# Sliding-window attention: each unit's scores in one piece, two units ahead of its values

### What does this kernel compute?

```python
band = (dist >= 0) & (dist <= WINDOW)               # WINDOW = BLOCK = 128
bias = rel_bias(dist, rel_table)
logits = einsum('nbqkgd,nbskd->nbkgqs', q, kb) * ATTN_SCALE + bias
logits = where(valid, logits, NEG_INF)
p = sink_softmax(logits, sinks)                     # one more column, exp(sink), in the sum
o = einsum('nbkgqs,nbskd->nbqkgd', p, vb)
y = o.reshape(N, S, D_MODEL) @ w_o
```

### What was edited?

A unit's scores are no longer two pieces with a fill between. All four identity matmuls come first, then all four key matmuls, in one piece. They are emitted right behind the values of the unit two before, and the two or three fills of a unit follow in one row. ScalarE's exponentials stay two for each unit, one ahead of the first fill's work and one behind it. The two parts of the sample unit's scores are also emitted in one piece.

```diff
--- before.py
+++ after.py
@@ -65,7 +65,9 @@
 
 
 
-MIX = [("scores", 0, 0), ("scores", 0, 1)]
+MIX = []
+for _n in range(2):
+    MIX += [("scores", _n)] + [(_what, _n, _kb) for _kb in range(2) for _what in ("exp",)]
 
 
 def attention_order():
@@ -92,15 +94,16 @@
 
     limit = len(BETWEEN) - 3
     for n in range(SAMPLE + 1):
+        out.append(("values", n))
+        ahead = n + 2 if n + 2 <= SAMPLE else None
+        if ahead:
+            out += [("scores", ahead), ("exp", ahead, 0)]
         if n < SAMPLE:
-            out.append(("scores", n + 1, 0))
+            out.append(("attn", n))
         fill()
-        if n:
-            out.append(("attn", n - 1))
-        if n < SAMPLE:
-            out.append(("scores", n + 1, 1))
-            fill()
-        out.append(("values", n))
+        if ahead:
+            out.append(("exp", ahead, 1))
+        fill()
 
         if 5 * (n + 1) > 2 * n_fill:
             fill()
@@ -517,24 +520,26 @@
         pe.wait_ge(*at("ident"))
         pe.wait_ge(*at("esr"))
 
-        def scores(n, kb):
-
-            if n:
-                pe.wait_ge(*at("exp", n - 1, kb))
+        def scores(n):
+
             t = TILE_OF[n]
             pe.wait_ge(*at("q_even", t, NCH - 2))
             pe.wait_ge(*at("q_odd", t, NCH - 1))
             i, g = UNITS[n]
             q0, q1 = BLOCKS[i]
-            k0, k1 = BLOCKS[i - 1 + kb]
-            for p in range(2):
-                h0 = 8 * g + 4 * p
-                e.matmul(ps[:, 2 * kb + p, 0:512], lhsT=IDB[:, :], rhs=TB[:, 1 - kb, h0:h0 + 4, :], start=True, stop=False)
-            for p in range(2):
-                rows = slice(64 * p, 64 * p + 64)
-                mm = e.matmul(ps[:, 2 * kb + p, 0:512], lhsT=KP[rows, g, k0:k1], rhs=SB[rows, 4 * g:4 * g + 4, q0:q1],
-                              start=False, stop=True)
-            mm.then_inc(*done("scores", n, kb))
+            for kb in range(2):
+                if n:
+                    pe.wait_ge(*at("exp", n - 1, kb))
+                for p in range(2):
+                    h0 = 8 * g + 4 * p
+                    e.matmul(ps[:, 2 * kb + p, 0:512], lhsT=IDB[:, :], rhs=TB[:, 1 - kb, h0:h0 + 4, :], start=True, stop=False)
+            for kb in range(2):
+                k0, k1 = BLOCKS[i - 1 + kb]
+                for p in range(2):
+                    rows = slice(64 * p, 64 * p + 64)
+                    mm = e.matmul(ps[:, 2 * kb + p, 0:512], lhsT=KP[rows, g, k0:k1], rhs=SB[rows, 4 * g:4 * g + 4, q0:q1],
+                                  start=False, stop=True)
+                mm.then_inc(*done("scores", n, kb))
 
         def sample_scores(part):
 
@@ -621,7 +626,8 @@
                 if a[0] < SAMPLE:
                     scores(*a)
                 else:
-                    sample_scores(a[1])
+                    sample_scores(0)
+                    sample_scores(1)
             elif what == "fill":
                 fill(*a)
             elif what == "values":
@@ -754,7 +760,7 @@
             query(0, m)
         act.wait_ge(*at("own_bf"))
         for what, *a in MIX:
-            if what == "scores":
+            if what == "exp":
                 n, kb = a
                 if n >= 2:
                     act.wait_ge(*at("values", n - 2))
@@ -991,9 +997,7 @@
         for m in range(1, NCH, 2):
             query(0, m)
         for what, *a in MIX:
-            if what == "scores":
-                continue
-            elif what == "fill":
+            if what == "fill":
                 kind, t, m = a
                 if kind == "o":
                     x_add_o(t, m)
```

### What did one profiled run look like?

The page is one execution under the profiler, slowest core; times in us unless marked ns, Lnnn a source line. Parts: engine busy times, 40 slices in busy tenths (PEclk is TensorE's granted clock), DMA queues, the critical chain, the costliest instruction groups (busy, mean ns, idle before and its releaser), DMA issues.

```text
span 1589.9 us, 23168 instructions; the slowest of 8 cores (1585.2 to 1589.9 us)
## 1 busy us (share of the span) xinstructions
PE 1500.7 (94%) x8322; PEld 767.8 (48%) x8322; DVE 643.9 (41%) x1148; ACT 409.7 (26%) x723; POOL 148.5 (9%) x278
## 2 busy tenths in 40 slices
PE   1879999989999999999998999997999999999996
PEld 0334554545555555555555444444555555555553
DVE  1775766842243224322386133435124322421257
ACT  2421111431101110111342666673210011011133
POOL 1000001010000000000001112211000000100000
PEclk9999999999999999999999999999999999999998
DMA  9532216442132223222114877774222212322224
GB/s 199 143 76 64 41 25 63 37 65 33 29 45 34 34 29 45 34 34 33 28 25 68 121 104 108 107 107 74 40 36 38 41 33 30 46 33 40 41 60 173
DMA packets 64144, 96.02 MB, mean 60 GB/s; under 512 B 17154, under 2 KB 34050, under 8 KB 64002
## 3 DMA queue, kind: packets, MB, share of 16 engines
q0 software_dynamic: 47888, 70.99, 31.5%
q1 hardware_dynamic: 16146, 23.54, 4.8%
HBM read 153.22 MB, written 14.30 MB: 105 GB/s over the span
## 4 chain that ended last, share of the span: by engine, by line
PE 90%; DVE 4%; DMA 2%; issue 2%; ACT 1%; SPq 1%; DVEq 0%; ACTq 0%; POOLq 0%
PE ps L429 41%; PE ps L409 23%; PE ps L394 11%; PE ps L503 8%; PE ps L532 2%; DVE H L804 1%; PE ps L535 1%; DMA X<-xT 1%; PE ps L577 1%; PE ps L371 1%; PE ps L582 1%; DMA WR<-wp 1%; PE ps L485 1%; DVE YST L804 1%; SPq L1082 0%
## 5 line engine op out<-in xcount | busy, mean ns | idle before, releaser
L429 PE MATMUL ps<-H,WR 128*128 128x448 bf16 (+1 forms) x3520 | 656.0, 348 | 7.9 <-DVE H L804 7.3
L429 PEld LDWEIGHTS ps<-H,WR 128*128 128x128 bf16 x3520 | 341.3, 97 | 321.4 <-issue 16.5
L409 PE MATMUL ps<-SB,WR 128*128 128x448 bf16 (+1 forms) x2080 | 387.4, 347 | 1.0 <-DMA WR<-wp 1.0
L849 DVE TENSOR_TENSOR SB<-SG,ps 128x448 bf16<-128x448 f32 (+1 forms) x220 | 133.8, 608 | 510.3 <-PE ps L429 508.3
L685 ACT ACTIVATE SG<-ps 128x448 f32<-128x448 f32 (+1 forms) x220 | 117.4, 534 | 722.2 <-PE ps L429 722.2
L409 PEld LDWEIGHTS ps<-SB,WR 128*128 128x128 bf16 x2080 | 200.8, 97 | 184.7 <-issue 1.4
L1071 POOL DMA_DIRECT2D WR<-wp x266 | 140.7, 531 | 1349.0 <-PE ps L429 601.2
L835 DVE TENSOR_TENSOR X<-X,ps 128x448 f32<-128x448 f32 (+1 forms) x280 | 167.3, 609 | 162.9 <-PE ps L409 162.5
L394 PE MATMUL ps<-H,WR 128*128 128x448 bf16 (+1 forms) x960 | 195.5, 362 | 13.7 <-DVE H L804 7.4
L394 PEld LDWEIGHTS ps<-H,WR 128*128 128x128 bf16 x960 | 94.5, 99 | 114.5 <-issue 32.0
L655 ACT ACTIVATE SQ<-X 128x448 bf16<-128x448 f32 (+2 forms) x160 | 84.2, 567 | 137.8 <-DVE X L835 98.4
(11 more groups left out here) (98 smaller groups left out, 541.3 us busy)
## 6 DMA issues: line engine op xcount, KB each, us to landing
WR<-wp POOLq DMA_DIRECT2D x234, 256.0 KB, 4.8
X<-xT SPq DMA_DIRECT2D x4, 1792.0 KB, 27.4
WR<-wp POOLq DMA_DIRECT2D x32, 224.0 KB, 3.9
yT<-YST SPq DMA_DIRECT2D x4, 1792.0 KB, 6.3
Bscr<-REP SPq DMA_DIRECT2D x2, 1536.0 KB, 6.5
X<-xT SPq DMA_DIRECT2D x8, 225.0 KB, 15.2
yT<-YST SPq DMA_DIRECT2D x4, 320.0 KB, 3.4
TB<-Bscr POOLq DMA_DIRECT2D x2, 512.0 KB, 16.5
```

Source lines behind the costliest of these rows:

```text
L409: mm = e.matmul(ps[:, b, 0:n], lhsT=w[:, k, :], rhs=src[:, k, c0:c1], start=k == 0, stop=k == npl - 1)
L429: mm = e.matmul(ps[:, b, 0:n], lhsT=w[:, k, :], rhs=H[:, k, c0:c1], start=k == 0, stop=k == NCH - 1)
L849: e.tensor_tensor(out=SB[:, jj, c0:c1], in0=SG[:, SG_NO[l, j, ti] % 3, 0:n], in1=ps[:, bank["up", l, j, ti], 0:n], op=ALU.mult).then_inc(* ...
```

### What were the times without the change?

| what | us |
|---|---|
| median of 3 runs (lowest to highest) | 1633.35 (1592.86 to 1881.5) |
| the profiled execution, its own time | 1591.4 |
| its span on the slowest core | 1589.9 |
| TensorE busy, of that span | 1500.7 (94%) |
| VectorE busy | 643.9 (41%) |
| ScalarE busy | 409.7 (26%) |
| share of the chain that ended last that is TensorE | 90% |

### Did it help?

About level: a run takes 0.31% less time than it did.

The changed kernel took 1588.35 us (median of 7 runs, 1585.74 to 1590.66). Against the kernel before, on the same chip, the ratio is 0.9969, with a 95% interval of 0.9955 to 0.9983: 0.31% or some 5 us faster (2.7 to 7.2 by the interval). In some executions one half of the chip or both run at a lowered clock (the 1633.35 and 1881.5 us among the times before are two of these); the ratios here leave those out, so times are compared by ratios and not by medians.

The account below looks back on a forecast made before the run. The prediction took TensorE to set the pace in the attention stage: 1592 us, less 6 for shape changes paid once per unit, plus 2 for waits at the stage's start, gives 1588 us, with a range of 1579 to 1600.

Parts of the forecast that it names:

- What the change cut: Attention stage, TensorE's path: shape changes around a half score cost 0.19 us, paid once per unit, not twice; 6 us less.
- Being two units ahead: Order of scores in the attention stage: given no gain in the sum, only a cost at the start, estimated at 2 us.
- The sum: Whole kernel: 1592 us, less 6 for shape changes, plus 2 at the start of the stage, gives 1588 us.
- The start of the stage: Attention stage's start: two units' scores ahead of the first values, each waiting for ScalarE's 1.02 us exponentials; 2 us given back.
- No wait for exponentials in the middle: Between units' values: ScalarE's work of about 3.7 us fits within TensorE's some 5.3 us, so no wait expected.
- the way to 1624 us: Attention stage: ScalarE's queue comes late by 1.1 us in each unit, scores wait 32 times; slower by over 2%: 0.04.

### Why was the prediction right?

**What the change cut: right, in mechanism and in size.** The prediction said that TensorE sets the pace in the attention stage, and that it loses about 0.1 us whenever consecutive matmuls use the array in another shape (all 128 rows, or 64 rows twice), so that one piece of scores for each unit in place of two saves 0.19 us, 6 us over 32 units. This is the main cause of the measured outcome: for the same 1,236 matmuls at full clock, TensorE's busy time on core 1 from the first score to the last unit's values (the stretch) fell from 193.69 to 187.73 us, 5.96 us, while its idle time went from 3.42 to 3.86. Putting 64 changes of shape back, with the new order of the work kept, raised the busy time by 6.58 us to 194.31, and the time was that of the kernel before again (ratio 1.0011, 0.9999 to 1.0023). Taking the other 64 changes out of the scores, by one key matmul over all 128 rows in place of each pair over 64 (which leaves half of the scores with the bias alone), lowered it by 6.63 us to 181.10, and the time was 0.7% below the kernel before. Both give 0.10 us for a change. TensorE's busy time also moves by 1 to 2 us with its waits: it was 187.00, 187.73 and 188.59 us in three kernels with the same matmuls and as many changes of shape. The price is good to a few hundredths of a microsecond.

Weight loads (PEld) show the same from the other side. At a change of shape the load neither runs nor is seen to wait for anything, mostly for 0.2 to 0.4 us. Before the key matmuls' weights this gap occurs once for each piece of scores. In the kernel before, where L535 are the key matmuls, by the waits of that queue (us in total, times, longest):

```profile
PEld ps L535 <- issue: 27.1, 64, 0.4
```

And after, where they are L540:

```profile
PEld ps L540 <- issue: 13.6, 32, 0.4
```

Ahead of the projections' weights such gaps fell from 77 to 35 as well. Ahead of the identity matmuls' weights they rose from 18 to 34, because each unit's scores now stand right behind values, which use the array in a third shape (64 output columns).

The Trainium skill, TensorEngine Tiling (Array Packing), under Key Properties, says that a change of the tiling mode, not of the tile alone, drains TensorE. The traces agree in that the key matmuls pay some 0.10 us at either edge, and only where the shape differs.

**Being two units ahead: rightly given no gain of its own.** The sum had no term for it. With scores two units ahead but still in halves, busy time stayed at 193.76 us. That order did take 2.1 us of waits out of the stretch, but work behind the stretch took 1.7 us longer on core 1, and the time could not be told from before (0.9993, 0.9982 to 1.0005). With whole scores one unit ahead the kernel first took 1593.94 us, a ratio of 1.0019: VectorE's product with the reciprocals stood in its queue behind the eviction of a projection that whole scores push back, and TensorE idled 12.02 us. With that one entry moved ahead of the projection, it took 1583.93 us, a ratio of 0.9951. What the new order does for whole scores, then, is to place the product ahead of the projections; that had not been part of the prediction's sum, and it is what keeps the 6 us from being lost again.

**The start of the stage: right in kind, 2 us foretold, 1.2 found.** The prediction expected two units' scores with no projection between them to wait for ScalarE's exponentials. These waits were 1.05 + 0.32 + 0.23 = 1.60 us after, against 0.41 before. On the timeline after:

```profile
876.36 0.59 PE L535 MATMUL ps<-TB,IDB 128*128 128x512 bf16 x2 [1.05 <-ACT PB L768]
...
877.27 0.59 PE L535 MATMUL ps<-TB,IDB 128*128 128x512 bf16 x2 [0.32 <-ACT PB L768]
...
880.37 0.59 PE L535 MATMUL ps<-TB,IDB 128*128 128x512 bf16 x2 [0.23 <-ACT PB L768]
```

**No wait for exponentials in the middle: right.** The prediction put ScalarE's work between two units' values at some 3.7 us against TensorE's 5.3. The three waits above are the only ones for exponentials; the way to 1624 us, in which ScalarE comes late in every unit, did not occur.

**What the sum left out.** Behind the stretch, up to the next layer's first gate matmul, lies a tail: the values of the last unit and of the samples, and the last 11 projections of the output. On core 1 it took 22.13 us before and 23.71 us after. In both kernels TensorE idles there twice, for 2.7 us before the samples' values and for 3.1 (before) or 3.3 us (after) before the last eight projections. Behind the first wait, or already in it, the granted clock fell to half speed (1.2 in place of 2.4 GHz) for some 3 us in both. Behind the second wait, the kernel before stayed at full clock on core 1:

```profile
1084.17 4.51 PE L503 MATMUL ps<-SB,WR 128*128 128x320 bf16 x32 [3.08 <-DVE SB L1015]
```

After, half speed fell on part of the same 32 matmuls, which took 1.67 us more:

```profile
1078.24 6.18 PE L506 MATMUL ps<-SB,WR 128*128 128x320 bf16 x32 [3.28 <-DVE SB L1019]
```

The granted clock, in the last column but two of the stretches after, in the middle of these matmuls:

```profile
1080.00:1082.00 2.00, 2.00 (x9) 1.08 (x8) 0.41 (x1) 0.00 (x0) 0.53 (x1) 0.50 0.16 18
```

At the same marks on all eight cores the tail took 22.1 to 23.2 us before and 23.7 to 24.7 after: the clock fell behind the second wait on four of the eight cores before, and on all eight after. So the stretch gave 5.5 us on core 1, the tail took 1.6 back, and the whole stage is 3.9 us shorter (219.24 to 215.30); on average over the cores it is 4.3 us shorter.

Of the 5.96 us, then, 2.0 came back, just the 2 us of the sum, but in part by luck. The start took 1.2, where the sum had all of it. The tail took 1.6 on core 1, for which the sum had nothing. In between, waits of 3.0 us for VectorE's product went and 2.0 us of others came, which the sum did not have either; some 0.2 us of gaps are put down to no wait.

### What carries over to other kernels?

Where TensorE sets the pace, group matmuls by the shape in which they use the array: count the changes of shape in one round of the loop, and price each by the start-to-start times of neighbouring groups, less the columns they stream. When a piece of TensorE work grows, look at every other engine's queue for an entry that is ready early but stands behind one that now comes late: one such entry cost the whole gain here, and moving it gave it back.

### What was not expected of the hardware?

A change of shape cost the same 0.10 us whether it was added (0.103) or taken away (0.104), though TensorE had ready work behind it each time.

In the tail the clock fell to half in or soon behind the first wait, of 2.7 to 2.8 us, on every core in the traces of all seven kernels, but behind the second, of 2.8 to 3.3 us, only on some. There it fell on four of eight cores before and on all eight after the change. It also fell on all eight with scores two units ahead in halves, and on none with whole scores one unit ahead and the product first, where this wait was 3.0 to 3.3 us. So the length of the wait alone doesn't decide it, and what does was not tried.
